# ScalarE copies the row numbers and most turned inputs; sums of squares and the convolution come one step later on VectorE

## The chip, the cores and the metric

One core of a Trainium2 chip runs the kernel. The metric is device time in microseconds (us). The kernel before took 3631.8 us, the median of three runs (3628.43 to 3638.65).

## The reference

One layer on 1024 tokens of width 1024, all float32. `h` starts as `x`.

```python
u = rmsnorm(h, mix_norm); proj = u @ w_in                      # 768 (A) + 2576 (B) + 1536 (C) columns
y_a = mixer_a(...)   # 8 heads, 2 for K and V, window of 2 chunks of 64, sinks, ALiBi, q and k normalised per head
y_b = mixer_b(...)   # Mamba-2: causal depthwise convolution of 4 taps, SiLU, scan by chunks, gate, norm
y_c = mixer_c(...)   # 8 heads, own chunk and 8 before, learned bias by distance, q and k normalised per head
h += concat(y_a, y_b, y_c) @ w_out                             # each with its own norm and gain
h += peer_ffn(rmsnorm(h, ffn_norm), ...)                       # below
h += sigmoid(rmsnorm(h, ple_norm) @ ple_w_gate) * (p @ ple_w_proj)
# peer_ffn: q = u @ w_query; scores with 2 x 128 sub keys per head; the 16 best pairs of each of 8 heads
#   act = gelu(sum over d of u[t] * peer_u[idx[t]]) * softmax(best scores);  out = sum of act * peer_v[idx[t]]
```

So each token reads 128 rows of `peer_u` and 128 of `peer_v`, 4 KB each: 1.07 GB in all.

## The kernel before, in words

**Tiles and groups.** 1024 tokens are 8 tiles of 128. Two tiles (`GT`) are a group, so there are four groups or **fronts**, 0 to 3. A front is all that comes before the expert rows: norm (`n1`), turning it for the matmuls (`n1_t`), projections (`p`), attention A (`a_*`), projection, convolution and SiLU of B's inputs (`x`), attention C (`c_*`), z, the scan of B (`b_*`), norms and turning of the three outputs (`y_t`), the output projection (`o`), the second norm (`n2`, `n2_t`) and the query projections and scores (`q_*`).

**Slots.** The expert rows run in slots. In slot n GpSimd gathers U row n (one row of `peer_u` for each of 128 tokens, L926) and, 44 slots behind (`BEHIND`), V row n - 44 (L940). VectorE multiplies the U row with the normalised input and sums it (`dot`, L1635). After each 32 slots ScalarE applies Gelu, VectorE weighs, TensorE turns the weights, ScalarE spreads them, and TensorE adds four V rows per step to the sum (`values`, L2076). U rows have 6 buffers and V rows 8; both get more (5 and 8) once the last front has given up its memory, at about slot 700. A gather waits for the buffer that it refills: U for a dot, V for a step of `values`. The part's V gathers also wait for its row numbers (`rows`): TensorE turns them, and a copy into `idx_v` (L1627, VectorE) makes them integers. This step stands 25 slots into the part.

**Order.** `whole_program` writes one list of steps. Every engine walks through the same list and does its own part of each step, in that order, with semaphores between them. Front 0 comes before the slots; `beside_slots` lays fronts 1 to 3 between the slots (`FRONT_SPANS`, slots 22 to 708) at a pace given by `PACE` (0.2 for a step that it does not name), and the gates of the tiles 0 to 6 (`g_*`) between slots 722 and 1064. The gate of tile 7 (`LAST`) closes the kernel. `blend` interleaves two lists evenly: `a_steps` (26 entries) with `x_steps` (15 entries).

**Banks.** `plan_banks` walks through the list and gives each output of TensorE one of 8 PSUM banks (4 from slot 25 on). It counts how many copies empty a bank, and TensorE waits for that count before it fills the bank again.

**What the change touches.**
- Turned inputs: TensorE turns four blocks of 128 x 128 into one bank, and one VectorE instruction of 128 x 512 multiplies them by a gain per row on their way to SBUF: `n1_t` (L1377, 4 per front), `y_t` (L1551, 8 per front: a, c and two halves of b for each tile), `g_t` (L1659, 2 per tile).
- Sums of squares: after the second half of a projection ScalarE squares the result into one of two buffers (`squares`, L993), VectorE sums it per head in the same step (`square_sums`, L1386), ScalarE takes the root in step `root` (L968) and VectorE multiplies (L1391 to L1404).
- Convolution: in step `x` TensorE projects one of 12 chunks, ScalarE makes four copies (L1081 to L1086, into `raw`, two buffers, and `xbc`), and VectorE in the same step adds three taps (`x_conv`, L1464). ScalarE's copy of chunk c waits for the convolution of c - 2.

Of the kernel before, what the change touches and what calls it, by code (L numbers as in the profile page):

```python
# [12 lines left out]
P = 128  # L13
# [21 lines left out]
GT = 2  # L35
# [89 lines left out]
def projected_steps(g):  # L125
    turn = lambda kind: [("c_turn", t, kind) for t in tiles_of(g)]
    sub = [("sub", j) for j in range(4)] if g == 0 else []
    return ([("p", g, "akv", 1)] + project(g, "aq") + [("root", g, "a")] + project(g, "ck") + sub + [("a_k", g)]
            + [("a_turn", t) for t in tiles_of(g)] + [("root", g, "ck")] + project(g, "cq") + turn("ck") + [("root", g, "cq")]
            + project(g, "cv") + turn("cq"))  # L130


def c_steps(g):
# [17 lines left out]
def x_steps(g):  # L151
    out = [("dt", g), ("dt_soft", g)]
    for c in range(XCH):
        out.append(("x", g, c))
        if c == 1:
            out.append(("cs", g))
    return out


def scan_steps(g):  # L160
# [139 lines left out]
    return out + last_steps()  # L300


class Bank:


# [35 lines left out]
def plan_banks():  # L341
# [9 lines left out]
    for n, step in order:  # L351
        kind, *at = step
        vacated = vacated or step == ("n1", 1) or (kind == "p" and at[1] == "q0")
        pool = range(4) if n >= 25 else range(6) if vacated else range(8)
        if kind == "p":
            g, unit, half = at
            for lt in range(GT):
                if half == 0 or unit == "akv":
                    plan.take(("p", g, unit, lt), pool, 1, copies_of.get(unit, 1), hold=True)
            for lt in range(GT):  # L360
                if half:
                    plan.release(("p", g, unit, lt))
        elif kind == "o":
            g, c, part = at
            for lt in range(GT):
                if part == 0:
                    plan.take(("o", g, c, lt), pool, 1, 1, hold=True)
            for lt in range(GT):
                if part == 3:
                    plan.release(("o", g, c, lt))  # L370
        elif kind in ("a_s", "c_s"):
            plan.take(step, pool, 2, 2 if kind == "a_s" else 1)
        elif kind == "a_v" and at[1] == 0:
            plan.take(("a_out", at[0]), pool, 1, 1, counted=False, hold=True)
        elif kind == "a_o":
            plan.release(("a_out", at[0]))
        elif kind == "c_v" and at[2] == 0:
            plan.take(("c_out", at[0], at[1]), pool, 1, GT, counted=False, hold=True)
        elif kind == "c_o":
            plan.release(("c_out", at[0], at[1]))  # L380
        elif kind in ("g_mm", "g_ple") and at[1] == 0:
            plan.take((kind, at[0]), pool, 2, 1, hold=(kind == "g_ple" and at[0] == LAST))
        elif kind in singles:
            plan.take(step, pool, 1, singles[kind])
        if n < BEHIND:
            at_acc = sorted({plan.last[b] for b in (4, 5) if b in plan.last})
        if n < 0:
            at_un = sorted({plan.last[b] for b in (6, 7) if b in plan.last})
# [565 lines left out]
def scalar_program(nc, act, k):  # L954
# [256 lines left out]
    def w_turn(m):  # L1211
        _, ps, copied_ = filled(("w_turn", m))
        act_fn(k.wT[:], ps[:, 0:PART], ACT.Copy).then_inc(copied_, 1)

    spread = k.spread[:, 32:].rearrange("k (b c q m) -> k b c q m", b=2, c=EDGE, q=Q)

    def spread_weights(b):
# [33 lines left out]
    for step in whole_program(LATER["ACT"]):  # L1251
# [56 lines left out]
            keep_un(*at)  # L1308
        elif kind == "gelu":
            gelu(*at)  # L1310
        elif kind == "w_turn":
            w_turn(*at)
        elif kind == "spread":
            spread_weights(*at)
        elif kind == "g_root":
            g_root(*at)
        elif kind == "g_p":
            g_p(*at)
        elif kind == "g_sig":
            g_sig(*at)  # L1320
# [5 lines left out]
def vector_program(nc, dve, k):  # L1326
# [295 lines left out]
    def rows_of_values(m):  # L1622
        _, ps, copied_ = filled(("rows", m))
        if m >= 2:
            _, here, count = k.v_slot((m - 1) * PART - 1)
            dve.wait_ge(here, count)
        nc.vector.tensor_copy(k.idx_v[:, m % 2, :], ps[:, 0:PART]).then_inc(copied_, 1)  # L1627

    def dot(n):
        t, j = divmod(n, KK)  # L1630
        row, here, count = k.u_slot(n)
# [37 lines left out]
    for step in whole_program(LATER["DVE"]):  # L1669
        kind, *at = step  # L1670
        if kind == "n1":
            if at[0] == 0:
                make_a_bias()
            inverse(k.n1_root, at[0] + 1, k.ms[:, 0:2], k.n1_rs)
        elif kind == "n1_t":
            n1_t(*at)
        elif kind == "p" and at[1] in ("akv", "aq", "ck", "cq") and at[2]:
            square_sums(at[0], at[1])
            if step == ("p", 0, "akv", 1):
                make_c_bias()  # L1680
            elif step == ("p", 0, "aq", 1):
                scale_gains()
        elif kind == "root":
            head_roots(*at)
# [5 lines left out]
            c_s(*at)  # L1690
        elif kind == "c_o":
            c_o(*at)
        elif kind == "x":
            x_conv(*at)
        elif kind == "dt":
            dt(*at)
# [17 lines left out]
            z_gate(*at)  # L1714
        elif kind == "b_n":
            inverse(k.bn_root, at[0] + 1, k.ms[:, 6:8], k.bn_rs)
        elif kind == "y_t":
            y_t(*at)
        elif kind == "o":
            o(*at)  # L1720
# [3 lines left out]
            top(*at)  # L1724
        elif kind == "g_norm":
            g_norm(*at)
        elif kind == "rows":
            rows_of_values(*at)
        elif kind == "slot" and at[0] < SEQ:
            dot(*at)  # L1730
        elif kind == "weigh":
# [2 lines left out]
            add_values(*at)  # L1734
        elif kind == "g_root":
            inverse(k.g_root, at[0] + 1, k.g_ms[:, 0:1], k.g_rs)
        elif kind == "g_t":
            g_t(*at)
        elif kind == "g_out":
            g_out(*at)  # L1740
# [497 lines left out]
```

## Time and profile before

| | |
|---|---|
| median of three runs | 3631.8 us |
| profiled execution, its own time | 3646.2 us |
| its span (first to last instruction) | 3644.5 us |
| TensorE busy | 2448.8 us (67%) |
| VectorE busy | 2235.2 us (61%) |
| GpSimd busy | 1958.9 us (54%) |
| ScalarE busy | 764.5 us (21%) |
| moved by DMA | 1320.09 MB, mean 362 GB/s |
| mean granted TensorE clock | 0.79 |

The page cuts the span into 40 slices of 91 us. Front 0 takes the first four; fronts 1 to 3 and the slots share the next 25; the last ten are slots and gates alone. The DMA share counts the time of all packets over 16 engines and can exceed 1 a little. Idle time in front of an instruction is put down to what ended it. Start times on VectorE are closer together than the durations, since the next instruction overlaps the end of the one before.

### The profile page before, as it was taken

How to read it: one execution, taken by the hardware profiler on the slowest of the kernel's cores; microseconds unless marked ns; L12 is line 12 of the kernel's file. 1: busy time of each engine (PE TensorE's matmuls, PEld its weight loads, DVE VectorE, ACT ScalarE, POOL GpSimd, SP SyncE). 2: the span in 40 equal slices, each digit the busy share in tenths (PEclk: the TensorE clock that was granted, in tenths of full speed). 3: DMA queues.
4: the chain of work that ended last, by engine and by line, in shares of the span. 5: the costliest groups of instructions: out<-in, count | busy, mean ns of one | idle time of the engine just before them, and what ended most of it. 6: DMA issues, size and time to landing. Idle time of an engine off the chain costs nothing.

```text
span 3644.5 us, 33798 instructions
## 1 busy us (share of the span) xinstructions
PE 2448.8 (67%) x10840; PEld 1189.5 (33%) x10840; DVE 2235.2 (61%) x5446; ACT 764.5 (21%) x1750; POOL 1958.9 (54%) x2064
## 2 busy tenths in 40 slices
PE   8887688776777767757667766767654345445555
PEld 4644345443333444432223443432221111111111
DVE  2322876658556776685555776695556677667750
ACT  2431222232121312230122222230111101011001
POOL 0000354545455665655555665665557777666763
PEclk9888897878988887768888877778776667667668
DMA  7333899998999999999999999999999999999996
GB/s 236 117 108 137 321 384 345 358 358 312 405 405 404 388 400 367 394 371 404 408 406 400 397 394 375 395 371 404 408 396 409 409 409 409 409 409 409 409 409 237
DMA packets 427462, 1320.09 MB, mean 362 GB/s; under 512 B 54280, under 2 KB 75920, under 8 KB 425112
## 3 DMA queue, kind: packets, MB, share of 16 engines
q0 software_dynamic: 294912, 1073.87, 75.1%
q1 hardware_dynamic: 132376, 244.06, 18.3%
q8 instruction: 89, 1.46, 0.2%
q14 instruction: 85, 0.70, 0.0%
HBM read 1290.69 MB, written 32.60 MB: 363 GB/s over the span
## 4 chain that ended last, share of the span: by engine, by line
DMA 38%; PE 28%; DVE 16%; POOL 9%; issue 6%; ACT 2%; SPq 0%; DVEq 0%; POOLq 0%; ACTq 0%
DMA v_ring<-peer_v,idx_v 20%; PE ps L2076 7%; DMA u_ring<-peer_u,idx_u 7%; DVE u_ring L1635 6%; PE ps L1814 6%; DMA front<-peer_u,idx_u 6%; POOL u_ring L926 4%; POOL v_ring L940 3%; DMA front<-peer_v,idx_v 3%; PE ps L1933 3%; PE ps L2009 3%; DMA front<-c_bias_all 2%; PE ps L1998 2%; POOL front L940 1%; PE ps L2106 1%
## 5 line engine op out<-in xcount | busy, mean ns | idle before, releaser
L1635 DVE CUSTOM_DVE_ANT_0 u_ring<-u_ring,ps 128x1024 f32<-128x1024 f32 x884 | 1064.4, 1217 | 476.4 <-DMA u_ring<-peer_u,idx_u 464.0
L926 POOL DMA_INDIRECT u_ring<-peer_u,idx_u x884 | 843.4, 954 | 946.0 <-DVE dots L1635 378.5
L940 POOL DMA_INDIRECT v_ring<-peer_v,idx_v x848 | 809.1, 954 | 572.2 <-PE ps L2076 338.0
L2076 PE MATMUL ps<-v_ring,spread 128*32 128x512 f32 x3392 | 606.7, 850 | 652.4 <-DMA v_ring<-peer_v,idx_v 652.3
L1814 PE MATMUL ps<-front 128*128 128x512 f32 x1024 | 462.0, 608 | 2.1 <-ACT front L1177 2.1
L2076 PEld LDWEIGHTS ps<-v_ring,spread 128*32 128x32 f32 x3392 | 122.4, 136 | 949.0 <-issue 946.6
L2076 PE MATMUL ps<-front,spread 128*32 128x512 f32 x704 | 137.7, 922 | 222.9 <-DMA front<-peer_v,idx_v 222.9
L1814 PEld LDWEIGHTS ps<-front 128*128 128x128 f32 x1024 | 196.0, 195 | 273.7 <-issue 273.3
L1635 DVE CUSTOM_DVE_ANT_0 front<-front,ps 128x1024 f32<-128x1024 f32 x140 | 170.1, 1220 | 108.5 <-DMA front<-peer_u,idx_u 107.3
L2009 PE MATMUL ps<-front 128*128 128x512 f32 x512 | 234.4, 615 | 0.0
L940 POOL DMA_INDIRECT front<-peer_v,idx_v x176 | 168.6, 958 | 62.8 <-issue 49.7
L1933 PE MATMUL ps<-front 128*128 128x256 f32 x768 | 194.0, 409 | 0.0
L1933 PEld LDWEIGHTS ps<-front 128*128 128x128 f32 x768 | 153.9, 206 | 55.0 <-issue 32.4
L926 POOL DMA_INDIRECT front<-peer_u,idx_u x140 | 133.2, 951 | 60.5 <-issue 30.5
L2009 PEld LDWEIGHTS ps<-front 128*128 128x128 f32 x512 | 99.2, 198 | 136.1 <-issue 136.1
L1442 DVE CUSTOM_DVE_ANT_0 front<-ps,front 128x640 f32<-128x640 f32 (+2 forms) x64 | 42.0, 657 | 149.5 <-PE ps L1901 94.2
L1464 DVE SCALAR_TENSOR_TENSOR front<-front,taps 128x256 f32<-128x256 f32 x144 | 69.7, 484 | 93.4 <-ACT hist L1086 89.9
L2076 PEld LDWEIGHTS ps<-front,spread 128*32 128x32 f32 x704 | 27.5, 144 | 297.3 <-issue 297.3
L1998 PE MATMUL ps<-front 128*128 128x512 f32 x256 | 120.5, 626 | 0.0
L2106 PE MATMUL ps<-front 128*128 128x512 f32 x256 | 117.9, 615 | 1.1 <-DVE front L1659 1.1
L1911 PE MATMUL ps<-ident,front 128*128 128x128 f32 x240 | 47.5, 332 | 81.7 <-ACT front L1070 81.7
L1901 PE MATMUL ps<-front 64*128 64x128 f32 x480 | 81.7, 322 | 23.6 <-DVE front L1435 8.2
(237 smaller groups left out, 3019.5 us busy)
## 6 DMA issues: line engine op xcount, KB each, us to landing
front<-w_in SPq DMA_DIRECT2D x76, 1024.0 KB, 11.7
front<-w_out SPq DMA_DIRECT2D x32, 1024.0 KB, 12.9
front<-peer_w_query SPq DMA_DIRECT2D x32, 1024.0 KB, 12.2
u_ring<-peer_u,idx_u POOLq DMA_INDIRECT x884
v_ring<-peer_v,idx_v POOLq DMA_INDIRECT x848, 11.9
front<-c_bias_all SPq DMA_DIRECT2D x32, 320.0 KB, 6.9
front<-x SPq DMA_DIRECT2D x16, 512.0 KB, 7.1
front<-cs_rows SPq DMA_DIRECT2D x8, 1024.0 KB, 8.1
```

The source lines that it names most:

```text
L926: nc.gpsimd.indirect_dma_start(row, None, io["peer_u"][0], bass.IndirectOffsetOnAxis(ap=k.idx_u[:, t % 2, j:j + 1], axis=0)).then_inc(here ...
L940: nc.gpsimd.indirect_dma_start(row, None, io["peer_v"][0], bass.IndirectOffsetOnAxis(ap=k.idx_v[:, m % 2, column:column + 1], axis=0)).the ...
L1464: ins = stt(a, k.raw[:, c % 2, j:j + NG], k.taps[:, c, j:j + 1], a, ALU.mult, ALU.add)
L1635: nc.vector.tensor_tensor_reduce(out=row, in0=row, in1=k.un_ps, scale=1.0, scalar=0.0, op0=ALU.mult, op1=ALU.add, accum_out=k.dots[:, t % ...
L1814: last = mm(ps, k.uT[:, half * WCH + c, cols(t)], w[:, c, :], start=(half == 0 and c == 0), stop=(half == 1 and c == WCH - 1))
L1901: last = mm(ps[:, n * P:(n + 1) * P], k.qT_c[side, i // 2, cols(t)], k.kT_c[side, i // 2, kt % 6, :], start=True, stop=True)
L1911: last = turn(ps[:, j * P:(j + 1) * P], k.c_logits[:, (first + n) % 2, at:at + P], ident)
L1933: last = mm(ps[:, 0:NG], w[j // WCH][:, j % WCH, c % 4 * P:(c % 4 + 1) * P], k.uT[:, j, :], start=(j == 0), stop=(j == DCH - 1))
L1998: last = mm(ps, k.uT[:, c, cols(t)], w[c // WCH][:, c % WCH, :], start=(c == 0), stop=(c == DCH - 1))
L2009: last = mm(ps, k.yT[:, k.o_chunks[part] + j, cols(t)], w[:, j, :], start=(part == 0 and j == 0), stop=(part == 3 and j == WCH - 1))
L2076: last = mm(k.acc_ps[32 * j:32 * j + 32, half * 512:(half + 1) * 512], centres[:, at:at + 32], row[:, half * 512:(half + 1) * 512], start= ...
L2106: last = mm(ps[:, half * 512:(half + 1) * 512], k.fT[:, c, :], k.wg[:, c, half * 512:(half + 1) * 512], start=(c == 0), stop=(c == DCH - 1))
```

## The change

Five edits, which belong to three ideas.

1. The copy of the row numbers (`rows_of_values`) moves from VectorE to ScalarE, with its two waits.
2. `by_scalar` names the turned inputs that ScalarE copies: `n1_t` and `y_t` from the tiles of front 1 on, `g_t` of all tiles but the last. ScalarE does each with four instructions (`copy_scaled`), one per 128 x 128 block, whose scale is a column of the gains; the bank then counts four copies in place of one.
3. VectorE sums the squares of a projection in a step of its own (`p_sum`), which comes after the first half of the next projection. The order of all other steps in `projected_steps` stays.
4. VectorE convolves chunk c in a step of its own (`x_conv`), which comes after the step of chunk c + 1; the last one closes `x_steps`. The list so grows from 15 to 27 entries, and `blend` lays the projections a little differently among the steps of attention A.
5. The dispatch of each engine follows.

```diff
@@ projected_steps
-    return ([("p", g, "akv", 1)] + project(g, "aq") + [("root", g, "a")] + project(g, "ck") + sub + [("a_k", g)]
-            + [("a_turn", t) for t in tiles_of(g)] + [("root", g, "ck")] + project(g, "cq") + turn("ck") + [("root", g, "cq")]
-            + project(g, "cv") + turn("cq"))
+    (aq0, aq1), (ck0, ck1), (cq0, cq1), (cv0, cv1) = (project(g, unit) for unit in PROJECTED)
+    sums = lambda unit: ("p_sum", g, unit)
+    return ([("p", g, "akv", 1), aq0, sums("akv"), aq1, ck0, sums("aq"), ("root", g, "a"), ck1] + sub + [("a_k", g)]
+            + [("a_turn", t) for t in tiles_of(g)] + [sums("ck"), ("root", g, "ck"), cq0, cq1] + turn("ck")
+            + [cv0, sums("cq"), ("root", g, "cq"), cv1] + turn("cq"))
@@ x_steps
             out.append(("cs", g))
-    return out
+        if c:
+            out.append(("x_conv", g, c - 1))
+    return out + [("x_conv", g, XCH - 1)]
@@
+def by_scalar(kind, t):
+
+    return t < LAST if kind == "g_t" else t >= GT
@@ plan_banks
-            plan.take(step, pool, 1, singles[kind])
+            t = at[1] if kind == "y_t" else at[0]
+            plan.take(step, pool, 1, 4 if kind in ("n1_t", "y_t", "g_t") and by_scalar(kind, t) else singles[kind])
@@ scalar_program
+    def rows_of_values(m):
+        _, ps, copied_ = filled(("rows", m))
+        if m >= 2:
+            _, here, count = k.v_slot((m - 1) * PART - 1)
+            act.wait_ge(here, count)
+        act_fn(k.idx_v[:, m % 2, :], ps[:, 0:PART], ACT.Copy).then_inc(copied_, 1)
+
+    def copy_scaled(key, dst, gains):
+
+        _, ps, copied_ = filled(key)
+        for c in range(4):
+            act_fn(dst[:, c, :], ps[:, c * P:(c + 1) * P], ACT.Copy, scale=gains[:, c:c + 1]).then_inc(copied_, 1)
+
+    def n1_t(t, half):
+        four = slice(4 * half, 4 * half + 4)
+        copy_scaled(("n1_t", t, half), k.uT[:, four, t % GT * P:(t % GT + 1) * P], k.mix_gain[:, four])
...
@@ vector_program
-        elif kind == "p" and at[1] in ("akv", "aq", "ck", "cq") and at[2]:
-            square_sums(at[0], at[1])
-            if step == ("p", 0, "akv", 1):
+        elif kind == "p_sum":
+            square_sums(*at)
+            if step == ("p_sum", 0, "akv"):
                 make_c_bias()
...
-        elif kind == "x":
+        elif kind == "x_conv":
             x_conv(*at)
```

## Rows read from the trace of the kernel before

**Rows 1.** The page: VectorE in part 2, and part 4's shares by engine
```profile
DVE  2322876658556776685555776695556677667750
...
DMA 38%; PE 28%; DVE 16%; POOL 9%; issue 6%; ACT 2%; SPq 0%; DVEq 0%; POOLq 0%; ACTq 0%
```

**Rows 2.** Windows: us, busy per engine, PEclk, DMA share, GB/s
```profile
440.00:484.00 44.00, 30.05 (x98) 18.47 (x99) 41.29 (x105) 11.08 (x23) 23.65 (x25) 0.81 0.87 306
...
546.00:670.00 124.00, 101.67 (x553) 70.42 (x552) 86.16 (x232) 38.11 (x119) 68.16 (x72) 0.81 0.95 361
670.00:812.00 142.00, 99.80 (x504) 56.61 (x504) 79.36 (x227) 40.16 (x86) 68.58 (x72) 0.78 0.93 345
812.00:900.00 88.00, 60.76 (x284) 29.90 (x284) 78.26 (x160) 30.30 (x64) 48.31 (x48) 0.77 0.86 309
900.00:1080.00 180.00, 144.28 (x553) 62.82 (x552) 91.04 (x216) 29.69 (x60) 88.61 (x94) 0.91 1.03 405
...
1367.00:1550.00 183.00, 129.63 (x712) 75.08 (x710) 125.58 (x324) 48.77 (x101) 112.38 (x118) 0.76 0.99 381
1550.00:1650.00 100.00, 63.42 (x300) 31.13 (x300) 86.60 (x187) 33.24 (x68) 59.83 (x62) 0.71 0.96 375
...
2366.00:2460.00 94.00, 59.05 (x287) 29.82 (x284) 85.08 (x185) 31.36 (x66) 57.81 (x59) 0.73 0.95 372
...
2700.00:3560.00 860.00, 409.34 (x1762) 122.62 (x1766) 571.17 (x1329) 98.48 (x206) 600.20 (x634) 0.66 1.03 409
```

**Rows 3.** Waits of the gather queue, 440 to 2700 us: total, times, longest
```profile
POOL v_ring L940 <- PE ps L2076: 315.9, 100, 8.0
POOL u_ring L926 <- DVE dots L1635: 313.6, 195, 14.8
```

**Rows 4.** Waits of TensorE, 440 to 2700 us
```profile
PE ps L2076 <- DMA v_ring<-peer_v,idx_v: 395.2, 94, 11.5
PE ps L1911 <- ACT front L1070: 66.5, 17, 15.6
...
PE ps L1891 <- ACT front L1162: 24.1, 3, 13.9
...
PE ps L1800 <- DVE front L1377: 7.0, 1, 7.0
```

**Rows 5.** Waits of VectorE, 440 to 2700 us
```profile
DVE hm L1386 <- ACT front L993: 63.9, 16, 7.9
DVE front L1464 <- ACT hist L1086: 56.9, 17, 8.0
DVE front L1442 <- DMA front<-c_bias_all: 42.7, 4, 13.3
...
DVE idx_v L1627 <- PE ps L2045: 21.9, 5, 5.2
```

**Rows 6.** Groups of instructions, whole run: busy, mean ns, idle before
```profile
L1551 DVE TENSOR_TENSOR front<-ps,out_gain 128x512 f32<-128x512 f32 x32 | 21.8, 688 | 20.4 <-PE ps L1891 20.1
...
L1377 DVE TENSOR_TENSOR front<-ps,mix_gain 128x512 f32<-128x512 f32 x16 | 11.0, 688 | 11.2 <-PE ps L1779 11.1
```

**Rows 7.** Groups of instructions, 440 to 2700 us, both engines
```profile
L1627 DVE CAST idx_v<-ps 128x32 uint32<-128x32 f32 x22 | 4.3, 195 | 21.9 <-PE ps L2045 21.9
...
L1033 ACT ACTIVATE kT_a<-ps,qk_gain 128x128 f32<-128x128 f32 x6 | 1.9, 371 | 0.0
```

**Rows 8.** Timeline of ScalarE: start, us, line, operation, count
```profile
815.87 4.78 ACT L1136 ACTIVATE front<-front,cs 128x128 f32<-128x128 f32 x16
```

**Rows 9.** Timeline of VectorE, front 1's norm: start, us, line, idle before
```profile
450.77 0.69 DVE L1377 TENSOR_TENSOR front<-ps,mix_gain 128x512 f32<-128x512 f32 x1
...
466.28 0.29 DVE L1386 TENSOR_REDUCE hm<-front 128x2 f32<-128x128 f32 x1 [1.41 <-ACT front L993]
```

**Rows 10.** Groups of VectorE, 812 to 900 us
```profile
L1551 DVE TENSOR_TENSOR front<-ps,out_gain 128x512 f32<-128x512 f32 x8 | 5.3, 689 | 7.0 <-PE ps L1891 7.0
```

**Rows 11.** Timeline of VectorE, front 2 before the scan
```profile
1569.81 0.69 DVE L1500 TENSOR_TENSOR front<-ps,dt 128x512 f32<-128x512 f32 x1 [4.82 <-PE ps L1958]
```

More of the change, by code:

```diff
@@ L1213, in w_turn, with y_t, g_t @@
         act_fn(k.wT[:], ps[:, 0:PART], ACT.Copy).then_inc(copied_, 1)
+    def rows_of_values(m):
[11 more added lines that the diff above has]
+        copy_scaled(("n1_t", t, half), k.uT[:, four, t % GT * P:(t % GT + 1) * P], k.mix_gain[:, four])
+    def y_t(which, t, half):
+        at = dict(a=0, b=4 + 4 * half, c=12)[which]
+        copy_scaled(("y_t", which, t, half), k.yT[:, at:at + 4, t % GT * P:(t % GT + 1) * P], k.out_gain[:, at:at + 4])
+    def g_t(t, half):
+        four = slice(4 * half, 4 * half + 4)
+        copy_scaled(("g_t", t, half), k.fT[:, four, :], k.ple_gain[:, four])
     spread = k.spread[:, 32:].rearrange("k (b c q m) -> k b c q m", b=2, c=EDGE, q=Q)
@@ L1310, in scalar_program @@
             gelu(*at)
+        elif kind == "n1_t" and by_scalar("n1_t", at[0]):
+            n1_t(*at)
+        elif kind == "y_t" and by_scalar("y_t", at[1]):
+            y_t(*at)
+        elif kind == "g_t" and by_scalar("g_t", at[0]):
+            g_t(*at)
+        elif kind == "rows":
+            rows_of_values(*at)
         elif kind == "w_turn":
@@ L1620, in g_norm @@
         ts(k.gates[:, kk // PH % 2, at:at + TOPK], k.gexp[:], k.gsum[:, 0:1], None, ALU.mult).then_inc(k.gates_full, 1)
[L1622 to L1627, printed above, removed]
     def dot(n):
@@ L1674, in vector_program @@
             inverse(k.n1_root, at[0] + 1, k.ms[:, 0:2], k.n1_rs)
-        elif kind == "n1_t":
+        elif kind == "n1_t" and not by_scalar("n1_t", at[0]):
             n1_t(*at)
-        elif kind == "p" and at[1] in ("akv", "aq", "ck", "cq") and at[2]:
-            square_sums(at[0], at[1])
-            if step == ("p", 0, "akv", 1):
+        elif kind == "p_sum":
+            square_sums(*at)
+            if step == ("p_sum", 0, "akv"):
                 make_c_bias()
-            elif step == ("p", 0, "aq", 1):
+            elif step == ("p_sum", 0, "aq"):
                 scale_gains()
@@ L1716, in vector_program @@
             inverse(k.bn_root, at[0] + 1, k.ms[:, 6:8], k.bn_rs)
-        elif kind == "y_t":
+        elif kind == "y_t" and not by_scalar("y_t", at[1]):
             y_t(*at)
@@ L1726, in vector_program @@
             g_norm(*at)
-        elif kind == "rows":
-            rows_of_values(*at)
         elif kind == "slot" and at[0] < SEQ:
@@ L1736, in vector_program @@
             inverse(k.g_root, at[0] + 1, k.g_ms[:, 0:1], k.g_rs)
-        elif kind == "g_t":
+        elif kind == "g_t" and not by_scalar("g_t", at[0]):
             g_t(*at)
```

## The prediction

> **What bounds the kernel now.** I read the page first and then asked the trace by stage. The page's chain of work that ended last puts 38% on DMA, 28% on TensorE and 16% on VectorE [rows 1]: the gathers of expert rows are the long pole, and the engines matter where they keep gathers from being issued. The table of windows says where that is. In the tail, 2700 to 3560 us, the DMA share is 1.03 and the traffic 409 GB/s [rows 2]. I take 1.03 as full. Nothing that shortens an engine's work there can move the end. The reader should look at the same column in the windows before it and work out, for each, length x (1 - share / 1.03), the time in which the transfer engines had too little to do [rows 2]:
> 440 to 484: 44 x 0.155 = 6.8 us; 546 to 670: 9.6; 670 to 812: 13.8; 812 to 900: 14.5; 1367 to 1550: 7.1; 1550 to 1650: 6.8; 2366 to 2460: 7.3. Together 66 us. In 900 to 1080 it is 0, at 405 GB/s.
> The bytes do not change and the tail is saturated, so a microsecond taken out of these 66 is a microsecond off the end, and a microsecond of an engine's idle time outside them is worth nothing. This is the ceiling of the whole change.
>
> Who starves DMA there: the gather queue waited 316 us for TensorE to free rows of V and 314 us for VectorE's dots to free rows of U [rows 3]. TensorE in turn waited 395 us for V rows that had not landed [rows 4], so over long stretches all of them wait for DMA and only the gaps count. In 812 to 900 us VectorE is busy 78.3 of 88 us, in 440 to 484 us 41.3 of 44 [rows 2]: there VectorE is the bound. In 546 to 812 us it is not; it idles, mostly for TensorE and for a transfer.
>
> **Part 1, row numbers of V.** 32 copies leave VectorE for ScalarE. Each is 195 ns, and VectorE idled 21.9 us ahead of five of the 22 in the middle stretch because TensorE had not reached the step [rows 5, 7]. One of these waits, 5.2 us [rows 5], lies at about slot 121 of front 1, ahead of the hole in 670 to 812 us; I count 2 us for it. ScalarE takes over the wait for TensorE and for the V rows of two parts ago. Behind it on ScalarE stands the work of the front, then Gelu of the part (slot 31 of 32), six slots later. The V gathers that need the numbers are issued 19 slots after the step (slot 44 of the next against 25), some 59 us at 3.1 us per slot (118 gathers, two per slot, in the 183 us from 1367 [rows 2]), so this wait cannot reach them. In the tail ScalarE is busy 98 of 860 us [rows 2]. Cost 0; if the cover were gone the price would be ScalarE's longest wait behind one step, tens of us, and it is not in sight.
>
> **Part 2, turned inputs on ScalarE.** Fronts 1 to 3 have 12 steps n1_t and 24 steps y_t, each 688 ns on VectorE [rows 6]; the tail has 14 of g_t, of the same shape. VectorE loses 36 x 0.69 = 25 us in the fronts. ScalarE gets four instructions per step, 128 x 128 with a gain per partition. Nearest rows: one such copy is 371 ns [rows 7], and sixteen activations of that size in a row take 4.78 us, 0.30 us each [rows 8]. So a step is 3 x 0.30 + 0.37 = 1.3 us (bounds 1.2 and 4 x 0.37 = 1.5), 200 instructions in all, 60 us spread over 2700 us, on an engine busy 30 of 88 us at its densest [rows 2].
> What it is worth, place by place:
> - Front 1's norm. The four n1_t stand between dots in the stretch where VectorE is the bound [rows 9]: they occupy 4 x 0.6 us (start to start, the next one overlaps), 2.5 us, and TensorE waited 7.0 us for one of them [rows 4]. Worth 2.5 us.
> - Front 1, 812 to 900 us. Eight y_t, 5.3 us busy, and 7.0 us of idle time ahead of them [rows 10]: 12.3 us of VectorE in a window with 14.5 us lost. ScalarE's y_t of b start only after its own norm, as before. The idle time partly moves to the next step that needs TensorE. I count half: 6 us (bounds 3 and 12).
> - Fronts 2 and 3. After the y_t of front 2 VectorE waits 4.8 us for TensorE's turn of the scan [rows 11]; what is taken away ahead of it makes that wait longer. The y_t of b are followed by stretches at full DMA. I count 1.5 us for each front, 3 us.
> - Tail, g_t: 14 x 0.69 us at DMA share 1.03: 0. The last gate, which is on the ending path, stays on VectorE.
> - Front 0: VectorE is busy two to three tenths [rows 1]; its steps stay, and nothing waits long for them: 0.
> Where the change adds a wait: TensorE's first projection waits for all four n1_t. On VectorE each queued behind a dot; on ScalarE the four follow each other. I take this as even.
>
> **Part 3, sums of squares one projection later.** VectorE idled 63.9 us in 16 places waiting for ScalarE's squares [rows 5]. The order of steps on TensorE and ScalarE is the same as before, and so is VectorE's own order, but the dots of the slots between now go first. The waits nearly vanish. They fell mostly where DMA is full; only front 1's first, 1.4 us [rows 9], falls into a hole. Worth 1.4 us. Behind the later sums stand the roots and TensorE's turns; one half projection and some three slots lie between (9 us), against two sums and the root, under 4 us if each piece is 0.7 like the rows of that width [rows 6]. Bounds 0 and 1 us per front; I take 0, since 9 is well above 4. At g = 0 there are no slots between, so nothing moves.
>
> **Part 4, convolution one step later.** 56.9 us of waits in 17 places [rows 5]. Again most lie where the share is about 1. In front 1 the last of them comes just ahead of the attention scores, where VectorE then waits up to 13.3 us for the bias rows [rows 5]; the transfer decides when that ends, so what the convolution gives up is added to it. I count 2 us for 546 to 670 us. Two side effects: ScalarE's copy of chunk c + 1 still needs the convolution of c - 1, which now comes one step later, leaving one step of slack in place of two (about 3 slots, 9 us); and the list that is blended with the attention steps has 27 entries in place of 15, so TensorE's projections come a little earlier and the bank plan shifts. No row shows this order; by the 9.6 us lost there it can give or take at most about 5 us, and I take 0. The new steps' default pace, 0.2 each, stretches 357 units of a front by 1%: 0. SyncE's steps keep their places; only its copy of the cumulative sums is asked for earlier.
>
> **The sum.** 2 + 2.5 + 6 + 3 + 1.4 + 2 = 17 us, of the ceiling of 66; I round it down to 15, as the half of a hole that is filled tends to reappear at the next wait (c_s on its bias rows, TensorE on Exp, 66.5 us [rows 4], are untouched). The sum is made against the profiled execution, 3646.2 us, and gives 3631.2, a ratio of 0.9959. The median of the timed runs is 3631.8 us, 0.4% lower than the profiled one; the ratio gives **3617 us**. About 0.3%, 11 us, is what this kernel's measurement can tell from no change.
>
> **Rivals.**
> A. The waits only change their name. DMA is the bound and VectorE, freed of waits for ScalarE and TensorE at 1386, 1464, 1551 and 1627, waits for the same TensorE at the next step. For it: 395 us of TensorE's waits are for V rows [rows 4], and 13.8 of the 66 us lie in 670 to 812 us where none of the moved work stands. Against it: in 812 to 900 us VectorE is 89% busy. It gives 0 to -8 us, 3624 to 3632. That the waits move and the time does not is also how the change would fail to do what it says.
> B. More: the lead that VectorE gains carries over into later holes, so that the attention holes shrink too. Half of 66 us, -33 us: 3599. Against it: the lead is capped by six U buffers.
> C. Slower: ScalarE becomes the late link in TensorE's handovers. Nine times (three fronts; n1, y of a and c, y of b) TensorE needs all four turned tiles; ScalarE takes 4 x 1.3 = 5.2 us where VectorE took 2.75, +2.4 us each, or 22 us, and in front 1, where TensorE already waited 13.9 us on ScalarE's norm [rows 4], it is paid in full. It decides once ScalarE's fourth copy ends over 2 us after TensorE's last turn. Only the 5 us of parts 1, 3 and 4 stand against that, so it gives +17 us: 3649. Against it: TensorE itself needs about as long for sixteen turns, so ScalarE follows it with one step's lag.
> The Trainium skill (ScalarE: Activation LUTs, section "Rules for kernel authors") says to keep multiplications on VectorE and not on ScalarE. By that rule rival C is what happens; the rows agree as to the price of a step, 1.3 us against 0.69, and differ in that the slower engine is the idle one.
>
> **How the numbers follow.** Forecast (-8 to -25 us) 0.47, A 0.28, B 0.10, C 0.15. The range takes in A and B and the near half of C: 3595 to 3640. Faster by over 0.3% is B and most of the forecast, 0.50; within 0.3% is A, the near end of the forecast and the near part of C, 0.37; slower 0.13.
>
> **What the profile would show.** Part 1: the copy of the row numbers among ScalarE's rows, none of VectorE's waits on it. Part 2: four rows of 128 x 128 on ScalarE of 0.3 to 0.4 us; DMA share in 812 to 900 us up from 0.86 to over 0.9. Part 3 and 4: the two waits, 63.9 and 56.9 us, below 15 together; if VectorE's waits for U rows and for TensorE's scores grow by as much and the shares by window stay, A holds. C would show as TensorE waiting for ScalarE's new lines. The forecast is wrong if the holes of front 1 stay as deep, or if the blended order opens a new one in the convolution stage.

## The result, and the profile after

The changed kernel takes 3627.6 us (median of 20 runs, 3621.6 to 3633.5) against 3637.1 us of the kernel before in the same number of runs (3628.4 to 3650.0). The ratio is 0.9974, 95% interval 0.9967 to 0.9981: about 9.5 us faster, which is clear of noise, and less than the 0.3% that I had set as the bound of a difference worth the name. I had forecast a ratio of 0.9959.

The profiled execution took 3632.7 us, its span 3631.0, against a span of 3644.5 before. One caution for all that follows: the profile of before is of an execution 9 us slower than its kernel's median (3646.2 against 3637.1), so a stage of a single profile may be off by some microseconds, and times are compared by medians and ratios.

The page after: busy times, traffic in 40 slices, and the chain of work that ended last by engine.

```profile
PE 2450.6 (67%) x10840; PEld 1182.7 (33%) x10840; DVE 2203.5 (61%) x5364; ACT 820.9 (23%) x1981; POOL 1951.4 (54%) x2064
...
GB/s 236 118 112 152 321 401 404 363 320 340 406 405 404 395 397 377 401 336 404 409 407 404 378 406 363 407 363 403 409 389 409 409 409 409 409 409 409 409 409 234
...
DMA 42%; PE 26%; DVE 12%; POOL 10%; issue 6%; ACT 3%; SPq 0%; POOLq 0%; DVEq 0%; ACTq 0%
```

ScalarE has 56 us more than before, VectorE 32 us less. The chain has moved from TensorE and VectorE (28% and 16% [rows 1]) to DMA, 42%. In the traffic the sixth and seventh slices rose from 384 and 345 GB/s to 401 and 404. The ninth and tenth went from 358 and 312 to 320 and 340, the seventeenth and eighteenth from 394 and 371 to 401 and 336. Since the stages now come earlier, a slice does not hold the same work as before; the windows by step do.

The windows of the changed kernel, cut at the same steps as those of before; the columns are those of [rows 2].

```profile
434.00:474.00 40.00, 30.80 (x99) 18.75 (x100) 38.11 (x99) 15.38 (x40) 23.34 (x25) 0.84 0.91 328
545.00:650.00 105.00, 88.68 (x525) 60.16 (x525) 88.19 (x244) 35.43 (x119) 65.22 (x69) 0.89 1.03 405
650.00:786.00 136.00, 94.65 (x487) 54.69 (x485) 76.00 (x212) 38.02 (x81) 69.03 (x73) 0.78 0.92 342
786.00:874.00 88.00, 55.41 (x271) 31.07 (x272) 70.60 (x146) 38.66 (x96) 42.12 (x45) 0.73 0.81 305
874.00:1058.00 184.00, 150.75 (x566) 65.28 (x564) 92.93 (x219) 30.37 (x62) 91.06 (x97) 0.92 1.03 405
1346.00:1525.00 179.00, 134.65 (x732) 76.55 (x731) 123.54 (x315) 50.28 (x107) 111.12 (x117) 0.79 1.00 388
1525.00:1625.00 100.00, 48.79 (x264) 24.00 (x262) 75.55 (x161) 36.49 (x91) 54.52 (x56) 0.68 0.90 342
2349.00:2443.00 94.00, 54.31 (x268) 28.37 (x266) 79.20 (x173) 36.31 (x95) 54.39 (x56) 0.68 0.94 365
2700.00:3550.00 850.00, 410.17 (x1762) 122.67 (x1766) 553.18 (x1285) 115.72 (x272) 588.42 (x624) 0.67 1.03 408
```

Set side by side with [rows 2], the stages of front 1 are: norm 306 to 328 GB/s, attention A and convolution 361 to 405, attention C 345 to 342, outputs and scan 309 to 305. The scan of front 2 falls from 375 to 342 GB/s, that of front 3 from 372 to 365. With 409 GB/s, the traffic of the tail, as full, the three scan windows lacked 38.3 us before (88 x (1 - 309/409) = 21.5, then 8.3 and 8.5) and lack 48.9 us after (22.4, 16.4, 10.1). That stage, where I had placed 9 of my 17 us, got worse by 10.6 us.

The new instructions, from the groups of the whole run:

```profile
L1236 ACT ACTIVATE front<-ps,out_gain 128x128 f32<-128x128 f32 x96 | 26.1, 384 | 28.0 <-PE ps L1925 28.0
...
L1236 ACT ACTIVATE front<-ps,ple_gain 128x128 f32<-128x128 f32 x56 | 16.0, 367 | 110.1 <-PE ps L2129 110.1
...
L1236 ACT ACTIVATE front<-ps,mix_gain 128x128 f32<-128x128 f32 x48 | 13.0, 392 | 7.3 <-PE ps L1813 7.2
...
L1230 ACT ACTIVATE idx_v<-ps 128x32 uint32<-128x32 f32 x32 | 6.3, 196 | 265.9 <-PE ps L2079 257.0 <-issue 8.8
```

They are what was priced: 371 ns had been the row, 367 to 392 ns are measured; eight of them in a row take 2.17 us (below), 0.27 us each. A step of four is thus 1.1 us, a little under the bounds of 1.2 to 1.5 us. No table load stands at their line.

The waits of VectorE between 440 and 2700 us in the changed kernel:

```profile
DVE u_ring L1671 <- DMA u_ring<-peer_u,idx_u: 426.3, 250, 5.3
DVE front L1485 <- PE ps L1935: 77.4, 26, 9.6
DVE front L1485 <- DMA front<-c_bias_all: 48.8, 4, 15.0
...
DVE front L1549 <- ACT front L1153: 25.9, 6, 8.8
```

In the kernel before, the first two of these waits were:

```profile
DVE u_ring L1635 <- DMA u_ring<-peer_u,idx_u: 312.7, 185, 5.0
DVE front L1442 <- PE ps L1901: 63.9, 19, 9.7
```

The two old waits of [rows 5], for the squares and for the last of the convolution's copies, 63.9 and 56.9 us, are gone from the list. U rows are waited for longer, 426 us against 313, and TensorE's scores 77 us against 64: 127 us more, for 121 us of old waits. Where DMA is full that costs nothing. The wait at L1549 is new: 25.9 us in six places, two per front, for ScalarE's L1153. TensorE's list shows the other end of it:

```profile
PE ps L2019 <- DVE front L1563: 36.8, 6, 12.9
```

L2019 is the scan's `b_diag`, which needs VectorE's masked decay. Before it waited less for the same:

```profile
PE ps L1985 <- DVE front L1520: 14.8, 8, 3.8
```

**The new wait, step by step.** ScalarE in front 1, from the last turned output on:

```profile
792.72 2.17 ACT L1236 ACTIVATE front<-ps,out_gain 128x128 f32<-128x128 f32 x8 [2.31 <-PE ps L1925]
796.70 4.78 ACT L1146 ACTIVATE front<-front,cs 128x128 f32<-128x128 f32 x16 [1.81 <-DMA front<-cs_rows]
801.50 1.28 ACT L1149 ACT_TABLE_LOAD   x1
802.79 1.91 ACT L1149 ACTIVATE front<-front 128x2048 f32<-128x2048 f32 x1
804.61 0.97 ACT L1262 ACTIVATE spread<-wT 32x16 f32<-32x16 f32 x4
805.60 0.38 ACT L1153 ACTIVATE front<-ps 128x256 f32<-128x256 f32 x1
```

VectorE at the same time:

```profile
796.61 0.68 DVE L1544 TENSOR_TENSOR front<-ps,rows 128x512 f32<-128x512 f32 x1
806.09 0.42 DVE L1549 TENSOR_TENSOR front<-ps,tri 128x256 f32<-128x256 f32 x1 [8.80 <-ACT front L1153]
```

L1153 is ScalarE's copy of the turned B (`b_cb`), and VectorE's mask L1549 in the same step has to come after it, since both copies of the bank are counted in order. In the list, `b_cb` comes behind `b_seg`: sixteen Relu (L1146), a table load and the Exp (L1149) over the rows of cumulative sums, which wait for a transfer. VectorE reaches the mask at 797.3 us, having no y_t to do and little to wait for, and stands for 8.8 us with dots queued behind it. In the kernel before it reached the same step at 827.35 us, 2.2 us after ScalarE's copy had ended:

```profile
824.77 0.38 ACT L1143 ACTIVATE front<-ps 128x256 f32<-128x256 f32 x1
```

```profile
827.35 0.42 DVE L1506 TENSOR_TENSOR front<-ps,tri 128x256 f32<-128x256 f32 x1
```

Between the two kernels VectorE reaches this step 30 us sooner, ScalarE's copy ends only 19 us sooner.

### The profile page after: what moved, and what is told of

Read it like the earlier page. It is cut to its first block, busy times and chain, and to the rows that moved or that the text cites. A ratio compares the mean times of both kernels' runs of the same rounds, so it can differ in the third digit from the quotient of the medians.

```text
span 3631.0 us, 33954 instructions
## 1 busy us (share of the span) xinstructions
PE 2450.6 (67%) x10840; PEld 1182.7 (33%) x10840; DVE 2203.5 (61%) x5364; ACT 820.9 (23%) x1981; POOL 1951.4 (54%) x2064
## 4 chain that ended last, share of the span: by engine, by line
DMA 42%; PE 26%; DVE 12%; POOL 10%; issue 6%; ACT 3%; SPq 0%; POOLq 0%; DVEq 0%; ACTq 0%
DMA v_ring<-peer_v,idx_v 17%; DMA u_ring<-peer_u,idx_u 14%; DMA front<-peer_u,idx_u 7%; PE ps L2110 7%; DVE u_ring L1671 5%; PE ps L1848 4%; POOL u_ring L936 4%; POOL v_ring L950 4%; PE ps L2032 3%; PE ps L2043 3%; PE ps L1967 2%; DMA front<-c_bias_all 2%; PE ps L1935 1%; DMA front<-cs_rows 1%; POOL front L950 1%
## 5 line engine op out<-in xcount | busy, mean ns | idle before, releaser
L2110 PE MATMUL ps<-v_ring,spread 128*32 128x512 f32 x3392 | 618.8, 866 | 633.9 <-DMA v_ring<-peer_v,idx_v 633.6
L1967 PE MATMUL ps<-front 128*128 128x256 f32 x768 | 184.4, 395 | 0.9 <-DVE a_max L1460 0.9
L1935 PEld LDWEIGHTS ps<-front 64*128 64x128 f32 x480 | 73.6, 232 | 47.5 <-issue 46.8
```

The source lines that it names most:

```text
L1935: last = mm(ps[:, n * P:(n + 1) * P], k.qT_c[side, i // 2, cols(t)], k.kT_c[side, i // 2, kt % 6, :], start=True, stop=True)
L1967: last = mm(ps[:, 0:NG], w[j // WCH][:, j % WCH, c % 4 * P:(c % 4 + 1) * P], k.uT[:, j, :], start=(j == 0), stop=(j == DCH - 1))
L2110: last = mm(k.acc_ps[32 * j:32 * j + 32, half * 512:(half + 1) * 512], centres[:, at:at + 32], row[:, half * 512:(half + 1) * 512], start= ...
```

## The experiments

Each group of kernels was timed on one chip together with the kernel before. The groups had different chips, so kernels of different groups are compared by their ratios to the kernel before. The first four hold one part of the change each.

**conv_only, turned_only, sums_only, rows_only.** The edits are the parts of the change itself. For the convolution alone:

```diff
+        if c:
+            out.append(("x_conv", g, c - 1))
-    return out
+    return out + [("x_conv", g, XCH - 1)]
```

> Only the convolution one step later (x_conv, list of 27 entries), all else as before. Theory 1 (the gain of the change sits in this part: in the trace of the changed kernel front 0 ends 6.3 us earlier, in the stage of attention A and x, and in front 1 the same stage loses 0.3 us of DMA time where it lost 9.1): -8 to -15 us against before. Theory 2 (as in the prediction, about 2 us, the rest of the difference comes from the turned inputs): 0 to -4 us, first dot still at 396 us.

Measured: 3633.5 us, ratio 0.9992 (0.9982 to 1.0002), 3 us faster (-1 to 7). The time is that of theory 2, the start of the slots that of theory 1: they did start at 390.6 us, but the 6 us were not kept. VectorE's wait at the mask has appeared here too, where no turned input has moved:

```profile
DVE front L1508 <- ACT front L1145: 6.8, 4, 3.9
```

> Only the turned inputs of fronts 1 to 3 and of seven gates on ScalarE. The prediction said -11.5 us (2.5 norm, 6 + 3 outputs). Theory 1 (freed VectorE only reaches the scan's mask step, b_cb, earlier and there waits for ScalarE, whose copy of B stands behind 16 Relu and an Exp): -3 to +4 us, VectorE's wait for ScalarE at the mask over 15 us, scan windows with more lost DMA time than before. First dot at 396 us, as nothing of front 0 changes.

Measured: 3637.3 us, ratio 1.0002 (0.9992 to 1.0012). The prediction's -11.5 us is refused; theory 1 has the time right. It has the size of the wait wrong: 6.5 us in one place, not over 15. The waits for the squares and for the convolution's copies are still there, 60.2 and 59.2 us, and may be what holds VectorE back; where its freed time went in this kernel was not isolated.

```profile
DVE hm L1416 <- ACT front L999: 60.2, 16, 6.6
...
DVE front L1536 <- ACT front L1149: 6.5, 1, 6.5
```

> Only the sums of squares one projection later. Prediction: -1.4 us. Rival: the 64 us of waits in the projection stages were worth more, -5 us. Both within what 5 rounds can tell only roughly; the wait of VectorE on ScalarE's squares should fall from 64 us to under 5, and DMA time lost in the projection stages should stay (2.8 us in front 1, under 1 in the others).

Measured: 3633.3 us, ratio 0.9994 (0.9983 to 1.0005), which does not tell -1.4 from -5. The wait for the squares is gone from VectorE's list, as expected.

> Only the copy of V's row numbers on ScalarE. Prediction: -2 us. Rival: 0, since the one wait of 5.2 us ahead of a hole only moves to the next score step that needs TensorE.

Measured: 3631.1 us, ratio 0.9985 (0.9975 to 0.9996), 5.5 us (1.5 to 9). It is the only part whose interval lies below 1. Its median gain is above the 2 us that I gave it, but the interval includes them. The four ratios' differences from 1 add up to -0.0027; the whole change has -0.0026. So what has to be explained is why the largest term, the turned inputs, is 0.

**outputs_back and outputs_twice** measure y_t by itself, once by leaving it on VectorE in the changed kernel, once by doubling it in the kernel before.

```diff
-    return t < LAST if kind == "g_t" else t >= GT
+    return t < LAST if kind == "g_t" else kind == "n1_t" and t >= GT
```

> The changed kernel, but all y_t stay on VectorE; n1_t and g_t go on being ScalarE's. Prediction's step (y_t on ScalarE worth 9 us): 9 us slower than the changed kernel, near before. Theory S (y_t on ScalarE is worth nothing, as VectorE then waits at the scan's mask and ScalarE starts the decay rows later): equal to the changed kernel within 3 us, mask wait under half of 25.9 us.

Measured: 3625.5 us, ratio 0.9972 (0.9963 to 0.9982), equal to the changed kernel. Moving y_t gave nothing. VectorE's wait at the mask is 15.7 us there, in three places, and not under half of 25.9 us as expected: y_t brings 10.2 us of that wait, the other parts bring the rest.

The same holds for the scan windows. By the sum used above those of outputs_back lack 44.6 us (304, 352 and 374 GB/s), so most of the loss from 38.3 us is there with y_t back on VectorE. Front 2's scan, 375 GB/s before, has 352 in conv_only and, in two kernels described below, 347 in conv_old_blend and 350 in blend_only, none of which moves y_t: that loss came with the convolution's part. A single profile is a weak witness here: in before, rows_only, sums_only and late_on_before, where VectorE does the same work in the scan, the three windows lack 33.5 to 42.0 us, and front 1's has 301 to 337 GB/s.

```diff
+        if t >= GT:
+            chain.link(tt(k.yT[:, at:at + 4, lt * P:(lt + 1) * P], ps.rearrange("p (c n) -> p c n", n=P),
+               k.out_gain[:, at:at + 4].unsqueeze(2).broadcast_to([P, 4, P]), ALU.mult))
         tt(k.yT[:, at:at + 4, lt * P:(lt + 1) * P], ps.rearrange("p (c n) -> p c n", n=P),
```

> The kernel before, with each of the 24 y_t multiplications of fronts 1 to 3 done twice on VectorE, one after the other (16.5 us more of VectorE work at the very places that the change relieved; same result). If VectorE's work there sets the pace, as the prediction had it for front 1 and partly for the others, the kernel gets 8 to 12 us slower. If it is slack, 0 to 3 us.

Measured: 3637.9 us, ratio 1.0008 (0.9995 to 1.0020): 3 us (-2 to 7) for 16.5 us of added work. The windows of the scans of fronts 1 and 2:

```profile
801.00:889.00 88.00, 62.66 (x283) 31.63 (x284) 80.42 (x163) 29.66 (x62) 46.17 (x46) 0.75 0.83 298
1539.00:1639.00 100.00, 62.81 (x300) 32.09 (x300) 91.52 (x191) 30.68 (x64) 60.52 (x62) 0.70 0.95 368
```

In front 2 VectorE is busy 91.5 of 100 us, 5 more than before, and the traffic falls only from 375 to 368 GB/s. In front 1 it falls from 309 to 298, which is 2.4 us lost for 5.5 us of added work; but late_on_before (below), with no work added, has 301 there, so this profile can't be told from scatter. Over the whole kernel, that VectorE was busy some 90% of these windows did not mean that it set the pace.

**copy_first and copy_first_late** test the new wait. ScalarE does its copy of B ahead of the Relu and Exp; the order of all other engines stays. The first version does so in all fronts, the second in fronts 1 to 3.

```diff
-        elif kind == "b_seg":
+        elif kind == "b_seg" and at[0] < GT:
             b_seg(*at)
         elif kind == "b_cb":
             b_cb(*at)
+            if at[0] >= GT:
+                b_seg(*at)
```

> The changed kernel, but ScalarE makes the scan's copy of B (b_cb) ahead of the Relu and Exp of the decay rows (b_seg) and not behind them, so that VectorE's mask step need not wait for both and for the DMA of the rows. Theory S (what the turned inputs and the convolution gave in front 1 came back as this wait: 25.9 us of VectorE in six places, and the scan windows lose 36.5 us of DMA time against 21.1 before): VectorE's wait at the mask gone, 5 to 12 us faster than the changed kernel, 3616 to 3623. Rival (the wait only moves to the next step, b_off, which needs the Exp itself, with nothing but two dots and a top step between): 0 to -3 us against the changed kernel, with the wait put down to the Exp's line.

Measured: 3618.2 us, ratio 0.9952 (0.9938 to 0.9965): 16 us faster than before and some 8 faster than the changed kernel. Theory S has the time and the wait: none is left at the mask. The rival is right in its form and wrong in its size: 8.7 us of waits in four places are now put down to the Exp.

> The changed kernel with ScalarE's copy of B ahead of Relu and Exp in fronts 1 to 3 only. In the first version front 0 paid for it: its scan starts at 243.6 us in place of 237.6 and its slots at 397.0 us in place of 390.3. If that is right, this run takes the slots' start back to 390 us and is 4 to 7 us faster than copy_first (3618), near 3612, ratio to before about 0.994. Rival: front 0 varies that much by itself; then equal to copy_first within 2 us.

Measured: 3610.1 us, ratio 0.9927 (0.9912 to 0.9942), 27 us faster than before, 17 faster than the changed kernel. It is 9 us faster than copy_first by the ratios, where 4 to 7 were expected. In front 0 ScalarE's first Relu starts at 224.9 us, as in the changed kernel (224.3), against 234.3 in copy_first, and the slots start at 391.0 us again. That front 0 paid in the first version rests on single profiles: copy_first's slots start at 397.0 us, those of the eight other kernels with the new order at 387.9 to 391.0. ScalarE in front 1 of this kernel, then VectorE:

```profile
790.00 0.38 ACT L1153 ACTIVATE front<-ps 128x256 f32<-128x256 f32 x1
793.59 4.79 ACT L1146 ACTIVATE front<-front,cs 128x128 f32<-128x128 f32 x16 [3.21 <-DMA front<-cs_rows]
...
799.68 1.91 ACT L1149 ACTIVATE front<-front 128x2048 f32<-128x2048 f32 x1
```

```profile
791.47 0.41 DVE L1551 TENSOR_TENSOR front<-ps,tri 128x256 f32<-128x256 f32 x1
791.86 1.22 DVE L1673 CUSTOM_DVE_ANT_0 u_ring<-u_ring,ps 128x1024 f32<-128x1024 f32 x1
...
801.62 1.23 DVE L1565 TENSOR_TENSOR front<-front 128x1024 f32<-128x1024 f32 x1 [4.52 <-ACT front L1149]
```

The copy ends at 790.4, VectorE's mask runs at 791.5 without a wait, and a dot, six instructions of the sorting and two of the scan follow before it stands 4.5 us at the step that needs the Exp. In the changed kernel it stood 8.8 us ahead of all of them. The three scan windows:

```profile
781.00:869.00 88.00, 62.49 (x284) 34.09 (x284) 71.83 (x149) 40.27 (x100) 46.94 (x49) 0.78 0.89 341
...
1516.00:1616.00 100.00, 52.38 (x272) 25.39 (x268) 78.35 (x167) 40.85 (x100) 57.45 (x59) 0.70 0.95 361
2335.00:2429.00 94.00, 52.44 (x268) 27.96 (x268) 80.96 (x177) 39.03 (x98) 55.61 (x59) 0.67 0.97 375
```

341, 361 and 375 GB/s, against 305, 342 and 365. By the sum used above they lack 34.2 us: 14.7 less than in the changed kernel.

**late_outputs_back, late_on_before, late_turned, late_conv** ask what the wait had swallowed. All have the late reorder: with y_t back on VectorE, on the kernel before, with the turned inputs alone, and with the convolution alone.

> As copy_first_late, but all y_t stay on VectorE. If the wait at the mask was what ate the gain of y_t on ScalarE, then with that wait gone y_t on ScalarE pays, and this run is 4 to 9 us slower than copy_first_late. If the work was in slack (as 16.5 us more of it cost 3.5 us in outputs_twice, 0.2 us per us), it is 0 to 3 us slower.

Measured: 3618.9 us, ratio 0.9954 (0.9939 to 0.9969), 8.8 us slower than copy_first_late by the medians, and five of its six runs lie above all six of that kernel. With the wait out of the way y_t on ScalarE is worth about what the prediction had said, 9 us.

> The kernel before with nothing but ScalarE's copy of B ahead of Relu and Exp in fronts 1 to 3. VectorE has no wait at the mask there, so if the reorder only takes away the wait that the change made, this is 0 to -3 us. If it is a gain of its own (TensorE's b_state and the banks are free earlier), -8 us or more, and what copy_first_late gains over the changed kernel says little of the change.

Measured: 3637.9 us, ratio 1.0004 (0.9995 to 1.0013). The reorder alone gives nothing, so what it repairs is something that the change made.

> The turned inputs on ScalarE and the reorder, nothing else. If the mask wait swallowed them: -8 to -13 us (the prediction's 11.5), against +1 us without the reorder. Rival (the turned inputs pay only once sums and convolution have also taken VectorE's waits away): -1 to -4 us.

Measured: 3635.4 us, ratio 0.9991 (0.9982 to 1.0000). This is the rival: 4 us better than without the reorder by the ratios, with intervals that overlap, and far from 11.5. The wait at the mask was not all that swallowed them; the turned inputs pay in full only together with the other parts. Which of these it takes was not isolated.

> The convolution one step later and the reorder, nothing else. Without the reorder it gave 3 us. If the mask wait swallowed its 5 us of front 0 and its holes in attention A: -8 to -12 us. Rival: -3 to -5 us, the wait at the mask was only 6.8 us in this kernel.

Measured: 3627.1 us, ratio 0.9980 (0.9970 to 0.9990), -7 by the ratio, -9 by the medians, against -3 to -4 without the reorder: between the two expectations, nearer the first. The intervals with and without the reorder overlap here too.

**conv_old_blend and blend_only** take the convolution's two halves apart: the delay, and the order of the list.

```diff
-    out += projected_steps(g) + blend(a_steps(g), x_steps(g)) + [("x_silu", g), ("c_bias", g, 0), ("c_bias", g, 1)]
+    out += projected_steps(g) + with_convolutions(blend(a_steps(g), x_steps(g))) + [("x_silu", g), ("c_bias", g, 0), ("c_bias", g, 1)]
```

> The kernel before with the convolution one step later, but the list of x_steps blended with its old 15 entries and the convolutions put in behind, so TensorE's order is that of before. If the delay itself gave what conv_only gave (3 to 4 us in the medians, first dot at 390.6 us in place of 396.6), this run does the same. If it is the shifted order of the projections, the first dot is back at 394 to 398 us and the time within 2 us of before.

In blend_only the list has its 27 entries and the convolution its old step:

```diff
+        if c:
+            out.append(("nothing", g, c - 1))
-    return out
+    return out + [("nothing", g, XCH - 1)]
```

> The kernel before with x_steps lengthened to 27 entries by empty steps, so that the projections of B's inputs lie among the steps of attention A as in the changed kernel, but the convolution is done in its old place. If the order of the projections is what gave in front 0 (57.2 us from the first score of attention A to the first of attention C in all four kernels with the new order, 64.0 to 66.9 with the old one), this run has 57 us there, slots from 391 us, and is 3 to 5 us faster than before. If it takes both, it stays within 2 us of before.

Measured: 3634.8 us, ratio 1.0000 (0.9991 to 1.0009), and 3640.4 us, ratio 1.0010 (0.9999 to 1.0021). The first and last start of TensorE's scores of attention C, in the kernel before, in conv_old_blend and in blend_only:

```profile
L1901 PE MATMUL ps<-front x480: 271/272/581, 151.6 to 2336.1; 64*128 64x128 f32 x160
```

```profile
L1912 PE MATMUL ps<-front x480: 270/272/580, 148.8 to 2323.9; 64*128 64x128 f32 x160
```

```profile
L1903 PE MATMUL ps<-front x480: 272/272/580, 145.6 to 2327.6; 64*128 64x128 f32 x160
```

The first start is front 0's. It is at 148.1 to 151.6 us in the eight kernels with the old order and at 143.4 to 146.0 in the nine with the new one. So the order of the projections is what gives in front 0, as expected, but blend_only as a whole is no faster; by the last start the lead on conv_old_blend is gone. One place where it is given back is front 2's scan, where blend_only has 350 GB/s against 375 before, 6 us by the sum used above; conv_old_blend, at 347, loses as much there. Neither half of the convolution's part is faster alone.

**bias_early** takes the next wait in line. In fronts 1 to 3 SyncE asks for the first two bias rows of attention C ahead of attention A; all else is copy_first_late.

```diff
+    bias = [("c_bias", g, 0), ("c_bias", g, 1)]
-    out += projected_steps(g) + blend(a_steps(g), x_steps(g)) + [("x_silu", g), ("c_bias", g, 0), ("c_bias", g, 1)]
+    out += projected_steps(g) + (bias if g else []) + blend(a_steps(g), x_steps(g)) + [("x_silu", g)] + ([] if g else bias)
...
-            filled(("a_s", g * GT + GT - 1, A_PAIRS - 1))
+            filled(("p", g, "cv", GT - 1) if g else ("a_s", g * GT + GT - 1, A_PAIRS - 1))
```

> As copy_first_late, and in fronts 1 to 3 SyncE asks for the first two bias rows of attention C ahead of attention A and not behind it. VectorE's waits for these rows (42 to 49 us in three or four places in all kernels so far) should fall by the front's first one, some 14 us each. If the holes of the attention C stage (23.6 us of DMA time in copy_first's three fronts) come from these waits, 5 to 10 us faster than copy_first_late. If the scores' wait for TensorE takes the place of it, 0 to 2 us.

Measured: 3593.1 us, ratio 0.9880 (0.9863 to 0.9897): 44 us faster than before, 17 more than copy_first_late and about twice what was expected. VectorE's wait for the bias rows in copy_first_late, and in this kernel:

```profile
DVE front L1487 <- DMA front<-c_bias_all: 43.3, 3, 15.7
```

```profile
DVE front L1488 <- DMA front<-c_bias_all: 4.8, 1, 4.8
```

The attention C windows of fronts 1 and 2 in copy_first_late:

```profile
650.00:781.00 131.00, 96.52 (x492) 56.80 (x488) 76.69 (x214) 38.21 (x81) 69.09 (x73) 0.77 0.95 353
...
1337.00:1516.00 179.00, 135.97 (x728) 77.25 (x727) 123.16 (x312) 49.86 (x104) 110.51 (x117) 0.76 0.99 387
```

Those of fronts 1, 2 and 3 in bias_early:

```profile
651.00:776.00 125.00, 98.32 (x492) 57.59 (x488) 78.04 (x216) 39.10 (x82) 70.32 (x74) 0.79 0.97 371
...
1331.00:1504.00 173.00, 135.30 (x729) 76.91 (x728) 123.56 (x315) 49.80 (x106) 111.44 (x118) 0.80 1.02 400
2138.00:2313.00 175.00, 135.67 (x736) 75.96 (x735) 123.69 (x310) 47.87 (x102) 111.59 (x119) 0.78 1.03 405
```

Front 3's, here at 405 GB/s, is at 384 in copy_first_late (2146 to 2335 us). By the sum used above the three windows lack 17 us here and 39 there, 22 us less; the kernel gained 17.

## Why the prediction was right or wrong

**Sign and range** held: faster, 3627.6 within 3595 to 3640. **Size** did not: 15 us forecast as a ratio of 0.9959, 0.9974 (0.9967 to 0.9981) measured, 9.5 us, below the bound that I gave half of the chance to exceed. That 9.5 us still lies within the forecast's band of 8 to 25 is partly luck: the largest term came to nothing, and part 1 came out higher than forecast.

**What bounds the kernel**: right that only holes in the DMA traffic count. The tail runs at 409 GB/s before and 408 after, with VectorE busy 553 of 850 us in place of 571 of 860, and the chain went to DMA. The ceiling of 66 us was mis-measured. It went by the DMA share, where the traffic is the better yardstick, as it is the bytes that stay the same: the same seven windows of [rows 2] lack 11.1 + 14.6 + 22.2 + 21.5 + 12.5 + 8.3 + 8.5 = 99 us by their GB/s against 409. It also left out a window as deep as one that it counted, attention C of front 3, 12 us by GB/s:

```profile
2178.00:2366.00 188.00, 130.15 (x736) 73.83 (x736) 127.59 (x327) 48.08 (x103) 115.08 (x122) 0.77 0.99 383
```

From the first slot to 2700 us the kernel before lacks 137 us in all, bias_early 92. With the earlier start of its slots, 6.5 us, this makes 52 us, and its span is 51 us shorter.

**Part 1, row numbers**: 2 us forecast, 5.5 us (1.5 to 9) measured. The direction is right, and VectorE's wait for them is gone from its list in rows_only; the size may have been low. By which stage the time came in was not isolated.

**Part 2, turned inputs**: this is the step that failed. 11.5 us forecast (2.5 norm, 6 in front 1's outputs and scan, 3 in fronts 2 and 3), 0 measured (turned_only 1.0002, outputs_back equal to the whole). The price was right (0.27 to 0.39 us per instruction), and so was the norm's window: 333 GB/s in turned_only and 342 in outputs_back, against 304 to 310 in five kernels that keep n1_t on VectorE, 3 to 4 us by the sum used above. The terms that failed are the 6 and the 3 us for y_t. I had taken VectorE's busy share in the scan windows as what sets the pace there, and had counted half of the time that it is spared as transfer time gained. outputs_twice shows that most of it was slack, 3 us for 16.5. The sentence "The idle time partly moves to the next step that needs TensorE" also named the wrong engine: in the changed kernel it moved to the next step that needs ScalarE, the mask behind Relu and Exp, 25.9 us in six places. ScalarE's copy for that step had ended 2.2 us ahead of VectorE in front 1; with VectorE freed it ends 8.8 us behind. DMA share in front 1's scan window, which I had said would rise from 0.86 to over 0.9, fell to 0.81. With the mask's wait taken away in the changed kernel y_t on ScalarE is worth 8.8 us. In turned_only the mask explains 6.5 us of wait, and the reorder gives back some 4 us of 11.5; the rest of that zero stays open.

**Part 3, sums**: 1.4 us forecast, 2 us (-2 to 6) measured: not contradicted, not shown.

**Part 4, convolution**: 2 us forecast, 3 us (-1 to 7) measured, with a different make-up: nothing from the delay alone and nothing from the order of the list alone, though the order, which I had put at 0, brings front 0's slots forward by some 5 us. Part of that is lost in front 2's scan, and perhaps at the mask.

**Rivals.** A had the nearest mechanism and is what happened to the largest term: a wait changed its name, but the name was ScalarE's. Its sign came by half: VectorE's waits for U rows and scores grew by 127 us for the 121 that vanished, but the shares by window did not stay. It gave 0 to -8 us; -9.5 is just past it, at the near end of the forecast's band. C, ScalarE late in TensorE's handovers, did not come about in that form: TensorE waits 2.6 us for the copies of the turned inputs and 4.8 us for those of the row numbers, where it had waited 3.9 for VectorE's. Here the Trainium skill's rule to keep multiplications on VectorE (ScalarE: Activation LUTs, section "Rules for kernel authors") holds by price, 1.1 us against 0.69 per step. By time it does not hold here: ScalarE's copies cost nothing in the changed kernel and are worth 8.8 us once VectorE need not wait at the mask. B's size, -33 us, is near what the repaired kernel reached, -27, but by another way than a carried lead.

## What to carry to other kernels

When a wait or some work is taken off an in-order engine, ask at which step it will stand next, and for each engine that this step needs (not only the one that it waited for so far) how far ahead that engine is now. Here the lead was 2.2 us in the old trace, and the order on the other engine had to change before y_t paid. Do not take an engine that is busy 89% of a stretch for the one that sets its pace: add work to it there and see what that costs. A gain that vanishes can sometimes be had back by a small reorder on the engine that is now waited for, as here, and parts that give nothing alone may pay together. Measure holes by bytes moved against the best stretch, not by busy share, and look at the wait that stands ahead of the deepest hole.

## What I had not expected

Asking for two transfers of 320 KB per front a stage earlier was worth 17 us, more than the five edits together; in the prediction I had named that wait, 42.7 us in four places [rows 5], and left it as a given. It was tried only on top of copy_first_late, not on the kernel before. And the parts are far from additive under repair: the late reorder is worth 0 alone (1.0004), some 4 us with the turned inputs and with the convolution, neither clear of noise, and 17 us with the whole change.
